# The low parts of the gated blocks: from GpSimd to VectorE, one unit behind the high parts

## The chip, the cores and the metric

The kernel runs on the 8 cores of one Trainium2 chip, one program on all of them, each core with its own share of the latent columns. There is no exchange between cores. The metric is the device time of the slowest core in microseconds (us); a run's time is compared with runs of the kernel before on the same chip.

## The reference

Two layers of a diffusion backbone on 512 latent tokens (a grid of 8 x 64) and 256 context tokens, width 1024, float32. Layer 0 mixes with a gated convolution, layer 1 with neighbourhood attention; each layer ends with a squared-ReLU MLP. Cut to what the change touches:

```python
def short_conv_mixer(h, w_in, w_conv, w_out):
    b_gate, c_gate, v = jnp.split(h @ w_in, 3, axis=-1)
    return (b_gate * depthwise_conv_centred(c_gate * v, w_conv)) @ w_out

def squared_relu_mlp(h, w1, w2):
    return jnp.square(jax.nn.relu(h @ w1)) @ w2
...
for i in range(DEPTH):
    h = modulate(rmsnorm(x, norm1_g[i]), sh1, sc1)
    y = short_conv_mixer(...) if i % 2 == 0 else neighbourhood_attention_mixer(...)
    x = x + gt1 * y
    x = x + gt2 * squared_relu_mlp(modulate(rmsnorm(x, norm2_g[i]), sh2, sc2), mlp_w1[i], mlp_w2[i])
```

The shifts, scales and gates (`sh1`, `sc1`, `gt1`, ...) come from `silu(c) @ ada_w`, six vectors per layer, for the latent tokens' `c` and for the context's `c_ctx`.

## The kernel before

A core holds its tokens (latent columns with neighbours, and the context) as 440 to 456 columns, channels on the 128 partitions. The weights stream through as units of 128 x 1024 words. Up to the start of attention a unit makes one block of 128 output channels: `narrow_units` runs 24 matmuls on TensorE, for each of 8 channel blocks k the products high x high, low weight x high and high weight x low. Every float32 operand is split for that into a high part (written in the type fp32r by ScalarE) and a low part (the rest, by a subtraction). For a weight, ScalarE's `split_hi` (L897) writes `w_hi` and VectorE's `split_lo` (L1121) writes `w_lo`, three units ahead of TensorE.

The units of layer 0 come in this order: 24 of the convolution's input (three for each channel block t: c_gate, v, b_gate), 8 of its output, then the MLP in four chunks of 16 units. In a chunk the first 8 units make hidden blocks (product, times `inv_rows` on VectorE at L1242, then ReLU and two squares on ScalarE, one into `g_hi` and one as plain float32 into `relu2`), and the next 8 multiply these blocks by the second matrix and add into the residual `x_kept` (VectorE, L1285).

The gated blocks that feed the convolution's output and the MLP's second matrix are split as well: `g_hi` by ScalarE, `g_lo` by GpSimd as soon as ScalarE is done (L559 for the convolution, 8 times; L564 for the MLP, 32 times, after `a_done`). The first unit that reads them waits block by block: before the third matmul of each k it waits for the `g_lo` of that k, so its 24th matmul waits for the last block's:

```python
for pass_, (split, act_) in enumerate(((WH, hi), (WL, hi), (WH, lo))):
    if ready and pass_ != 1:
        pe.wait_ge(ready[pass_ // 2], ready[2] + k + 1)
```

VectorE does per unit, in the order of the code: its part on the product (L1242 in the first half of a chunk), `split_lo` of the unit three ahead, and `ada_product` (L1135) once or twice, a multiply and sum of 128 x 1024 that makes the shift, scale and gate vectors alongside; some products end with a small sum (L1149). In the second half of a chunk the residual comes last. Each engine runs its own list in order; the lists are tied by semaphores only. GpSimd also clears a tile (L550), loads the attention's bias table and adds the mask to it (L552, L555), after the last block of the convolution.

Of the kernel before, what the change touches and what calls it, by code (L numbers as in the profile page):

```python
# [16 lines left out]
F32 = mybir.dt.float32  # L17
F32R = mybir.dt.float32r
ALU = mybir.AluOpType
# [5 lines left out]
KT = D // P  # L25
# [5 lines left out]
PAIRS = HEADS // 2  # L31
# [242 lines left out]
def build(nc, wts, adas, xh, xk, params, consts, rpb, out):  # L274
# [97 lines left out]
    with ExitStack() as es:  # L372
# [166 lines left out]
        @block.gpsimd  # L539
        def _(pool):  # L540
            pool.memset(ONES[:, :], 1.0).then_inc(ones_set, 1)
            pool.memset(EPSC[:, :], EPS).then_inc(ones_set, 1)
            pool.memset(CSI[:, :, :], 0.0).then_inc(ones_set, 1)


            for u in range(U_V):
                if u == U_CONV_OUT + 1:

                    pool.wait_ge(ada_mm, KT)
                    pool.memset(QQ[:, :, :], 0.0).then_inc(q_zero, 1)  # L550

                    pool.dma_start(BT[:, :, :], rpb).then_inc(rpb_in, 16)  # L552
                    pool.wait_ge(rpb_in, 16)
                    pool.wait_ge(tables_in, 16)
                    pool.tensor_tensor(BT[:, :, :], BT[:, :, :], free(MASK, [[0, PAIRS], [1, LK]]), ALU.add).then_inc(masked, 1)  # L555
                if 3 <= u <= U_CONV_OUT and u % 3 == 0:
                    t = u // 3 - 1
                    pool.wait_ge(g_hi, t + 1)
                    pool.tensor_tensor(GL[:, t, :], GF[:, t % 2, :], GH[:, t, :].bitcast(F32), ALU.subtract).then_inc(g_lo, 1)  # L559
                elif u >= U_MLP0 and (u - U_MLP0) % (2 * KT) < KT:  # L560
                    i, s = divmod(u - U_MLP0, 2 * KT)

                    pool.wait_ge(a_done, i * KT + s + 1)
                    pool.tensor_tensor(GL[:, s, :], AA[:, s % 2, :], GH[:, s, :].bitcast(F32), ALU.subtract).then_inc(g_lo, 1)  # L564

            pool.wait_ge(hl_done, 3 * KT)
            src = free(X[:, 0, QFIRST:QFIRST + 1], [[TOK, KT], [KCOLS, ROWS], [1, QCOLS]])
            pool.tensor_copy(XQ[:, :, :].rearrange("p k (r c) -> p k r c", r=ROWS), src).then_inc(hq_done, 1)
            pool.wait_ge(hq_done, 1)
            pool.wait_ge(am_set, 2)  # L570
            pool.tensor_tensor(HQ[:, :, :], XQ[:, :, :], free(AM[:, 2, 0, 0:1], [[1, KT], [0, NQ]]), ALU.mult).then_inc(hq_done, 1)
            pool.wait_ge(hq_done, 2)
            pool.wait_ge(*freed(("inv", 2)))
            rows = HQ[:, :, :].rearrange("p k (r c) -> p k r c", r=ROWS)
            pool.tensor_tensor(rows, rows, free(INV[:, QFIRST:QFIRST + 1], [[0, KT], [KCOLS, ROWS], [1, QCOLS]]), ALU.mult)\
                .then_inc(hq_done, 1)
            pool.wait_ge(hq_done, 3)
            pool.wait_ge(ada_set, len(ADA_TILES) // KT + KT - 1)
            pool.tensor_tensor(HQ[:, :, :], HQ[:, :, :], free(ADA[:, 1, 0, 0:1], [[1, KT], [0, NQ]]), ALU.add).then_inc(hq_done, 1)
# [536 lines left out]
        def _(dve):  # L1116
# [122 lines left out]
            def times_inverse(dst, src, n):  # L1239

                dve.wait_ge(*freed(("inv", n)))
                dve.tensor_tensor(dst, src[:, 0:TOK + 2], INV[:, :], ALU.mult).then_inc(dve_free, 1)  # L1242

            def conv(u):
                t, role = divmod(u, 3)
                if role == 1:
                    dve.wait_ge(units_done, u + 1)
                    dve.wait_ge(*freed(("unit", u - 1)))
                    if t >= 2:
                        dve.wait_ge(y_done, 2 * t - 2)  # L1250
                    dve.tensor_tensor(UU[:, t % 2, 1:LH + 1], bank(("unit", u))[:, 0:LH], CS[:, t % 2, 0:LH], ALU.mult)\
                        .then_inc(u_mul, 1)
                    dve.tensor_tensor(UU[:, t % 2, LH + 2:TOKH + 2], bank(("unit", u))[:, LH:TOKH], CS[:, t % 2, LH:TOKH],
                                      ALU.mult).then_inc(dve_free, 1)

                    ends = free(UU[:, t % 2, 1:2], [[EDGE_STEP, NEDGE]])
                    dve.wait_ge(*freed(("unit", u)))
                    dve.wait_ge(u_mul, t + 1)
                    dve.tensor_tensor(ends, ends, PAR[:, PC_EDGE:PC_EDGE + NEDGE], ALU.mult).then_inc(u_done, 1)
                elif role == 2:  # L1260
                    y = YY[:, t % 2, 0:UPAD - 2]
                    dve.wait_ge(y0_done, t + 1)
                    for tap in (1, 2):
                        if tap == 2:
                            dve.wait_ge(y_done, 2 * t + 1)
                        col = PC_CW + KT * tap + t
                        dve.scalar_tensor_tensor(y, UU[:, t % 2, tap:tap + UPAD - 2], PAR[:, col:col + 1], y,
                                                 ALU.mult, ALU.add).then_inc(y_done, 1)
                    dve.wait_ge(y_done, 2 * t + 2)
                    dve.wait_ge(units_done, u + 1)  # L1270
                    if t >= 2:
                        dve.wait_ge(g_lo, t - 1)
                    b_gate = bank(("unit", u))
                    dve.tensor_tensor(grid(GF[:, t % 2, 0:LK]), grid(b_gate[:, 0:LH])[:, :, 1:KCOLS + 1],
                                      grid(YY[:, t % 2, 0:LH])[:, :, 1:KCOLS + 1], ALU.mult).then_inc(dve_free, 1)
                    dve.tensor_tensor(GF[:, t % 2, LK:TOK], b_gate[:, LH:TOKH], YY[:, t % 2, LH + 1:TOKH + 1], ALU.mult)\
                        .then_inc(gf_done, 1)
# [19 lines left out]
            def unit(u):  # L1297
                if u < U_CONV_OUT and (u % 3 == 1 or u == U_CONV_OUT - 1):

                    conv(u)  # L1300
                if U_MLP0 <= u < U_V and (u - U_MLP0) % (2 * KT) < KT:
                    i, s = divmod(u - U_MLP0, 2 * KT)
                    dve.wait_ge(units_done, u + 1)
                    if i or s >= 2:
                        dve.wait_ge(a_done, i * KT + s - 1)
                    times_inverse(RV[:, s % 2, :], bank(("unit", u)), 1)
                elif U_K <= u < U_OUT:
                    p = u - U_K
                    dve.wait_ge(units_done, u + 1)
                    if p >= 2:  # L1310
                        dve.wait_ge(k_done, p - 1)
                    else:
                        dve.wait_ge(vt_done, PAIRS)
                    times_inverse(RW[p % 2][:, :], bank(("unit", u)), 2)
                if u < FIRST:
                    split_lo(u + FIRST)
                elif u > FIRST:
                    split_lo(split_next(u))
                for op in ada_order(u):
                    ada_product(op)  # L1320
                if u < U_CONV_OUT:
                    if u % 3 == 2 and u < U_CONV_OUT - 1:
                        conv(u)
                elif u < U_MLP0:
                    s = u - U_CONV_OUT
                    if s == 0:
                        scale_terms(1, 0, PC_N2, 32)
                    if s == KT - 1:
                        shift_columns(1)
                    if s:  # L1330
                        add_square(1, s - 1, TOK)
                    residual(u, s, 16, (xk_in, 16))
                    if s >= HALF:
                        scaled_lo(1, s - HALF)
                elif u < U_V:
                    i, s = divmod(u - U_MLP0, 2 * KT)
                    if s >= KT:
                        if i == 0:
                            dve.wait_ge(ada_set, groups_done[0])
                        if i == CHUNKS - 1 and s == KT:  # L1340
                            scale_terms(2, 1, PC_N1 + KT, 8)
                            shift_columns(2)
                        if i == CHUNKS - 1 and s > KT:
                            add_square(2, s - KT - 1, TOK)
                        residual(u, s - KT, 40, freed(("unit", u - 2 * KT if i else U_CONV_OUT + s - KT)))
                        if i == CHUNKS - 1 and s >= KT + HALF:
                            scaled_lo(2, s - KT - HALF)
                elif u < U_Q:
                    if (u - U_V) % 4 == 3:
                        v_copies((u - U_V) // 4)  # L1350
# [290 lines left out]
```

## Time and profile before

| what | value |
|---|---|
| median of 3 runs | 711.5 us (710.11 to 711.62) |
| the profiled execution | 711.94 us |
| its span on the slowest core (core 2) | 710.2 us (all cores 707.5 to 710.2) |
| TensorE busy | 694.0 us, 98% of the span |
| VectorE busy | 456.5 us, 64% |
| ScalarE busy | 271.1 us, 38% |
| GpSimd busy | 63.1 us, 9% |
| TensorE clock granted, mean | 0.989 of full speed |

The span runs from a core's first to its last instruction; the execution's time is 1.74 us longer than it. Matmuls overlap, so a matmul's own duration (about 0.36 us) is longer than the step from one to the next (about 0.20 us). In the rows below PE is TensorE, DVE VectorE, ACT ScalarE, POOL GpSimd; L727 is the line of the matmuls of `narrow_units`.

### The profile page before, as it was taken

How to read it: one execution, taken by the hardware profiler on the slowest of the kernel's cores; microseconds unless marked ns; L12 is line 12 of the kernel's file. 1: busy time of each engine (PE TensorE's matmuls, PEld its weight loads, DVE VectorE, ACT ScalarE, POOL GpSimd, SP SyncE). 2: the span in 40 equal slices, each digit the busy share in tenths (PEclk: the TensorE clock that was granted, in tenths of full speed). 3: DMA queues.
4: the chain of work that ended last, by engine and by line, in shares of the span. 5: the costliest groups of instructions: out<-in, count | busy, mean ns of one | idle time of the engine just before them, and what ended most of it. 6: DMA issues, size and time to landing. Idle time of an engine off the chain costs nothing.

```text
span 710.2 us, 9797 instructions; the slowest of 8 cores (707.5 to 710.2 us)
## 1 busy us (share of the span) xinstructions
PE 694.0 (98%) x3678; PEld 587.0 (83%) x3678; DVE 456.5 (64%) x784; ACT 271.1 (38%) x457; POOL 63.1 (9%) x54
## 2 busy tenths in 40 slices
PE   5999999999999999999999999999999999999996
PEld 3688899999999999999999999999999689754333
DVE  4467999999968898669955897575642445430002
ACT  5423242334537521652145423564323534312111
POOL 0000100103003200220012100220020000000000
PEclk9799999999999999999999999999999999999998
DMA  8998687978536587358867899734259865899970
GB/s 241 335 310 255 198 240 209 304 209 258 170 90 194 164 241 232 119 178 237 228 188 222 241 325 312 195 117 131 89 161 336 234 219 148 249 325 334 323 251 15
DMA packets 42958, 156.61 MB, mean 221 GB/s; under 512 B 4768, under 2 KB 5152, under 8 KB 42784
## 3 DMA queue, kind: packets, MB, share of 16 engines
q1 hardware_dynamic: 42768, 155.24, 71.3%
q0 software_dynamic: 144, 0.75, 0.4%
q8 instruction: 29, 0.48, 0.3%
q14 instruction: 17, 0.14, 0.1%
HBM read 155.71 MB, written 0.26 MB: 220 GB/s over the span
## 4 chain that ended last, share of the span: by engine, by line
PE 91%; DMA 4%; DVE 3%; issue 1%; SPq 0%; ACT 0%; DVEq 0%; ACTq 0%
PE ps L727 66%; PE ps L766 10%; PE ps L748 5%; DMA ada_tiles<-adas 3%; PE ps L772 2%; DMA ada_pe<-adas 2%; PE ps L634 1%; DVE ada_products L1135 1%; PE ps L840 1%; PE ps L610 1%; PE ps L824 1%; PE ps L662 1%; PE ps L668 1%; PE ps L690 1%; DVE w_lo L1121 1%
## 5 line engine op out<-in xcount | busy, mean ns | idle before, releaser
L727 PE MATMUL ps<-h_hi,w_hi 128*128 128x442 f32 (+1 forms) x480 | 175.5, 368 | 1.4 <-DVE w_lo L1121 1.4
L727 PE MATMUL ps<-h_hi,w_lo 128*128 128x442 f32 (+1 forms) x480 | 174.4, 366 | 0.0
L727 PE MATMUL ps<-h_lo,w_hi 128*128 128x442 f32 (+1 forms) x480 | 174.0, 365 | 0.0
L1135 DVE CUSTOM_DVE_ANT_0 ada_products<-ada_tiles,silu_rows 128x1024 f32<-128x1024 f32 x128 | 165.9, 1296 | 5.2 <-DMA ada_tiles<-adas 2.3
L897 ACT ACTIVATE w_hi<-raw_own 128x1024 fp32r<-128x1024 f32 x105 | 109.7, 1051 | 116.6 <-PE ps L727 108.5
L1121 DVE TENSOR_TENSOR w_lo<-raw_own,w_hi 128x1024 fp32r<-128x1024 f32 x105 | 130.4, 1244 | 10.6 <-ACT w_hi L897 10.2
L727 PE MATMUL ps<-g_hi,w_hi 128*128 128x440 f32 x320 | 116.2, 363 | 0.0
L727 PE MATMUL ps<-g_hi,w_lo 128*128 128x440 f32 x320 | 116.1, 363 | 0.0
L727 PE MATMUL ps<-g_lo,w_hi 128*128 128x440 f32 x320 | 115.7, 362 | 0.0
L727 PEld LDWEIGHTS ps<-h_hi,w_hi 128*128 128x128 f32 x480 | 90.4, 189 | 10.2 <-issue 3.1
L727 PEld LDWEIGHTS ps<-h_lo,w_hi 128*128 128x128 f32 x480 | 90.6, 189 | 7.2
L727 PEld LDWEIGHTS ps<-h_hi,w_lo 128*128 128x128 f32 x480 | 90.5, 189 | 6.9 <-issue 0.2
L727 PEld LDWEIGHTS ps<-g_hi,w_hi 128*128 128x128 f32 x320 | 60.2, 188 | 4.0
L727 PEld LDWEIGHTS ps<-g_lo,w_hi 128*128 128x128 f32 x320 | 60.1, 188 | 4.2
L564 POOL TENSOR_TENSOR g_lo<-relu,g_hi 128x440 fp32r<-128x440 f32 x32 | 40.5, 1266 | 257.2 <-ACT relu L978 257.2
L727 PEld LDWEIGHTS ps<-g_hi,w_lo 128*128 128x128 f32 x320 | 60.0, 188 | 3.8
L1242 DVE TENSOR_TENSOR scaled_by_inverse<-ps,inv_rows 128x442 f32<-128x442 f32 x32 | 19.8, 618 | 60.6 <-PE ps L727 60.6
L974 ACT ACTIVATE relu<-scaled_by_inverse 128x184 f32<-128x184 f32 x64 | 27.2, 472 | 67.7 <-DVE scaled_by_inverse L1242 67.7
L1381 DVE TENSOR_TENSOR normed_queries<-ps,ada 128x256 f32<-128x256 f32 x4 | 1.7, 424 | 70.2 <-PE ps L772 70.2
L1285 DVE SCALAR_TENSOR_TENSOR x_kept<-ps,ada,x_kept 128x184 f32<-128x184 f32 x80 | 32.1, 441 | 15.2 <-PE ps L727 12.9
L1242 DVE TENSOR_TENSOR scaled_rows<-ps,inv_rows 128x442 f32<-128x442 f32 x16 | 9.7, 618 | 30.2 <-PE ps L727 22.6
L559 POOL TENSOR_TENSOR g_lo<-conv_g,g_hi 128x440 fp32r<-128x440 f32 x8 | 11.3, 1414 | 150.7 <-ACT g_hi L948 150.7
(187 smaller groups left out, 669.0 us busy)
## 6 DMA issues: line engine op xcount, KB each, us to landing
raw_own<-wts SPq DMA_DIRECT2D x120, 512.0 KB, 5.6
ada_tiles<-adas SPq DMA_DIRECT2D x80, 512.0 KB, 5.3
ada_pe<-adas SPq DMA_DIRECT2D x16, 512.0 KB, 18.4
raw_w<-wts SPq DMA_DIRECT2D x14, 512.0 KB, 14.0
raw_h<-wts SPq DMA_DIRECT2D x14, 512.0 KB, 15.2
raw_ada<-wts SPq DMA_DIRECT2D x12, 512.0 KB, 10.1
raw_g<-wts SPq DMA_DIRECT2D x9, 512.0 KB, 13.7
raw_x<-wts SPq DMA_DIRECT2D x9, 512.0 KB, 17.6
```

Source lines behind the costliest of these rows:

```text
L559: pool.tensor_tensor(GL[:, t, :], GF[:, t % 2, :], GH[:, t, :].bitcast(F32), ALU.subtract).then_inc(g_lo, 1)
L564: pool.tensor_tensor(GL[:, s, :], AA[:, s % 2, :], GH[:, s, :].bitcast(F32), ALU.subtract).then_inc(g_lo, 1)
L727: mm = pe.matmul(dst[:, 0:tok], narrow(split, u)[:, k, :], act_[:, k, 0:tok], start=(k == 0 and pass_ == 0), stop=(k == KT - 1 and pass_ = ...
L748: mm = pe.matmul(bank(("v", 4 * half + c))[:, 0:TOK + 2], wide(split, u)[:, kk, c * P:(c + 1) * P], h[:, k, 0:TOK + 2], start=(k == 0 and ...
L766: mm = pe.matmul(dst[kk * NQ:(kk + 1) * NQ, :], queries[:, k0 + kk, :], raw[:, kk, :], start=first, stop=last)
L772: mm = pe.matmul(dst[:, j * NQ:(j + 1) * NQ], src(j), STACK, start=True, stop=True, skip_group_check=True)
L897: act.activation(WH[:, u % SPLITS, :], RAWS[PLACE_OF[u][0]][:, :], ACT.Copy).then_inc(hi_done, 1)
L974: ins = act.activation(RR[:, s % 2, a:b], RV[:, s % 2, a:b], ACT.Relu, bias=RV[:, s % 2, TOK + cond:TOK + cond + 1])
L1121: dve.tensor_tensor(*lo_parts(u)).then_inc(lo_done, 1)
L1135: dve.tensor_tensor_reduce(JUNK[:, :], AR[:, n % ADA_SLOTS, :], CB[:, cond, :], 1.0, 0.0, ALU.mult, ALU.add, ACC[:, cond, tile:tile + 1]). ...
L1242: dve.tensor_tensor(dst, src[:, 0:TOK + 2], INV[:, :], ALU.mult).then_inc(dve_free, 1)
L1285: ins = dve.scalar_tensor_tensor(X[:, k, a:b], y[:, a:b], ADA[:, 0, cond, gate + k:gate + k + 1], X[:, k, a:b], ALU.mult, ALU.add)
```

## The change

GpSimd's list loses both `g_lo` branches. It now waits until TensorE has finished the convolution's input units and then does the clearing, the load and the mask at once. VectorE gets a function `gate_lo`, called in `unit(u)` right behind `split_lo` and ahead of the `ada_product`s. It does the same subtraction one unit later: for the convolution in the first unit of the next channel block, for hidden block s of the MLP in the unit after it, so for the eighth block in the first unit of the second half.

```diff
-            for u in range(U_V):
-                if u == U_CONV_OUT + 1:
...
-                if 3 <= u <= U_CONV_OUT and u % 3 == 0:
-                    t = u // 3 - 1
-                    pool.wait_ge(g_hi, t + 1)
-                    pool.tensor_tensor(GL[:, t, :], GF[:, t % 2, :], GH[:, t, :].bitcast(F32), ALU.subtract).then_inc(g_lo, 1)
-                elif u >= U_MLP0 and (u - U_MLP0) % (2 * KT) < KT:
-                    i, s = divmod(u - U_MLP0, 2 * KT)
-
-                    pool.wait_ge(a_done, i * KT + s + 1)
-                    pool.tensor_tensor(GL[:, s, :], AA[:, s % 2, :], GH[:, s, :].bitcast(F32), ALU.subtract).then_inc(g_lo, 1)
+            pool.wait_ge(units_done, U_CONV_OUT)
+            pool.wait_ge(ada_mm, KT)
+            pool.memset(QQ[:, :, :], 0.0).then_inc(q_zero, 1)
...
+            def gate_lo(n, t, src):
+
+                dve.wait_ge(g_hi, n)
+                if n > KT:
+                    dve.wait_ge(a_done, n - KT)
+                dve.tensor_tensor(GL[:, t, :], src[:, t % 2, :], GH[:, t, :].bitcast(F32), ALU.subtract).then_inc(g_lo, 1)
...
                 elif u > FIRST:
                     split_lo(split_next(u))
+                if 3 <= u <= U_CONV_OUT and u % 3 == 0:
+                    gate_lo(u // 3, u // 3 - 1, GF)
+                elif U_MLP0 < u < U_V and 0 < (u - U_MLP0) % (2 * KT) <= KT:
+                    i, s = divmod(u - U_MLP0, 2 * KT)
+                    gate_lo(KT + i * KT + s, s - 1, AA)
                 for op in ada_order(u):
                     ada_product(op)
```

VectorE's list where the second half of the MLP's first chunk begins, before, from the eighth hidden block on (an ISA row is the adaptive product, its accumulator read or an empty instruction):

```order
L1242 TENSOR_TENSOR scaled_by_inverse<-ps,inv_rows 128x442 [waits act_free,a_done,units_done]
L1121 TENSOR_TENSOR w_lo<-raw_own_122,w_hi 128x1024 [waits hi_done]
L1135 ISA ada_products,ada_sums<-ada_tiles,silu_rows 128x1024 [waits ada_in2,ada_step]
L1135 ISA ada_sums 128x1
L1139 ISA [waits ada_step]
L1149 TENSOR_TENSOR ada<-ada_sums,params 128x1 x2
L1121 TENSOR_TENSOR w_lo<-raw_own_123,w_hi 128x1024 [waits hi_done]
L1135 ISA ada_products,ada_sums<-ada_tiles,silu_rows 128x1024 [waits ada_in3,ada_step]
```

The same place of the change, where line numbers are those of the new file:

```order
L1231 TENSOR_TENSOR scaled_by_inverse<-ps,inv_rows 128x442 [waits act_free,a_done,units_done]
L1110 TENSOR_TENSOR w_lo<-raw_own_122,w_hi 128x1024 [waits hi_done]
L1238 TENSOR_TENSOR g_lo<-relu_76,g_hi 128x440 [waits a_done,g_hi]
L1124 ISA ada_products,ada_sums<-ada_tiles,silu_rows 128x1024 [waits ada_in2,ada_step]
L1124 ISA ada_sums 128x1
L1128 ISA [waits ada_step]
L1138 TENSOR_TENSOR ada<-ada_sums,params 128x1 x2
L1110 TENSOR_TENSOR w_lo<-raw_own_123,w_hi 128x1024 [waits hi_done]
L1238 TENSOR_TENSOR g_lo<-relu_76,g_hi 128x440 [waits a_done,g_hi]
L1124 ISA ada_products,ada_sums<-ada_tiles,silu_rows 128x1024 [waits ada_in3,ada_step]
```

Two `g_lo` rows have come in: the seventh block's behind the first `w_lo`, and the eighth block's, which the second half needs last, behind an adaptive product and a second `w_lo`.

VectorE's list in the convolution, at the end of the first channel block, before:

```order
L1274 TENSOR_TENSOR conv_g<-ps,conv_y 128x184 [waits units_done,y_done]
L1276 TENSOR_TENSOR conv_g<-ps,conv_y 128x256
L1121 TENSOR_TENSOR w_lo<-raw_own_123,w_hi 128x1024 [waits hi_done]
L1135 ISA ada_products,ada_sums<-ada_tiles,silu_rows 128x1024 [waits ada_in3,ada_step]
L1135 ISA ada_sums 128x1
```

and of the change:

```order
L1270 TENSOR_TENSOR conv_g<-ps,conv_y 128x184 [waits units_done,y_done]
L1272 TENSOR_TENSOR conv_g<-ps,conv_y 128x256
L1110 TENSOR_TENSOR w_lo<-raw_own_123,w_hi 128x1024 [waits hi_done]
L1238 TENSOR_TENSOR g_lo<-conv_g,g_hi 128x440 [waits g_hi]
L1124 ISA ada_products,ada_sums<-ada_tiles,silu_rows 128x1024 [waits ada_in3,ada_step]
L1124 ISA ada_sums 128x1
```

One row has come in, between `w_lo` and the adaptive product; the lists of TensorE, ScalarE and SyncE are the same as before.

## Rows read from the trace of the kernel before

**Rows 1.** Busy time by stretch: length, then PE, PEld, DVE, ACT, POOL, granted clock, DMA.

```profile
79.00:85.00 6.00, 4.91 (x25) 4.15 (x24) 5.89 (x11) 2.14 (x4) 0.53 (x1) 1.00 0.97 291
...
206.00:510.00 304.00, 304.00 (x1515) 284.92 (x1514) 225.33 (x359) 133.46 (x214) 40.53 (x32) 1.00 0.67 198
510.00:710.00 200.00, 193.63 (x1022) 132.01 (x1020) 60.11 (x123) 59.28 (x118) 4.83 (x4) 0.99 0.73 232
```

**Rows 2.** The chain that ended last, one piece: start, us, what.

```profile
80.75 120.46 PE ps L727 x588
```

**Rows 3.** Waits of TensorE, whole span: total us, times, longest.

```profile
PE ps L727 <- DVE w_lo L1121: 1.4, 2, 1.1
```

**Rows 4.** Timeline 71 to 81 us (DVE, POOL, PE): start, us, instruction, idle before.

```profile
71.30 1.22 DVE L1121 TENSOR_TENSOR w_lo<-raw_own,w_hi 128x1024 fp32r<-128x1024 f32 x1
72.07 1.44 POOL L559 TENSOR_TENSOR g_lo<-conv_g,g_hi 128x440 fp32r<-128x440 f32 x1 [70.84 <-ACT g_hi L948]
72.43 2.16 DVE L1135 CUSTOM_DVE_ANT_0 ada_products<-ada_tiles,silu_rows 128x1024 f32<-128x1024 f32 x1
...
79.28 0.37 PE L727 MATMUL ps<-h_lo,w_hi 128*128 128x456 f32 x1
79.38 1.22 DVE L1121 TENSOR_TENSOR w_lo<-raw_own,w_hi 128x1024 fp32r<-128x1024 f32 x1
80.75 0.45 PE L727 MATMUL ps<-h_hi,w_hi 128*128 128x456 f32 x1 [1.09 <-DVE w_lo L1121]
```

**Rows 5.** Timeline 89 to 91 us (DVE, PE): the tenth unit's low part and first matmul.

```profile
89.16 1.22 DVE L1121 TENSOR_TENSOR w_lo<-raw_own,w_hi 128x1024 fp32r<-128x1024 f32 x1
...
90.75 0.37 PE L727 MATMUL ps<-h_hi,w_hi 128*128 128x456 f32 x1
```

**Rows 6.** Timeline 161 to 165 us (DVE, PE): start of the convolution's output units.

```profile
161.05 3.29 DVE L1121 TENSOR_TENSOR w_lo<-raw_own,w_hi 128x1024 fp32r<-128x1024 f32 x2
...
164.80 0.36 PE L727 MATMUL ps<-g_lo,w_hi 128*128 128x440 f32 x1
```

**Rows 7.** Timeline 317 to 322 us (DVE, ACT, POOL, PE): second chunk, second half begins.

```profile
317.72 1.22 DVE L1121 TENSOR_TENSOR w_lo<-raw_own,w_hi 128x1024 fp32r<-128x1024 f32 x1
318.86 1.22 DVE L1135 CUSTOM_DVE_ANT_0 ada_products<-ada_tiles,silu_rows 128x1024 f32<-128x1024 f32 x1
...
320.13 1.05 DVE L1149 TENSOR_TENSOR ada<-ada_sums,params 128x8 f32<-128x8 f32 x2
321.10 1.21 DVE L1121 TENSOR_TENSOR w_lo<-raw_own,w_hi 128x1024 fp32r<-128x1024 f32 x1
...
319.67 1.04 ACT L897 ACTIVATE w_hi<-raw_own 128x1024 fp32r<-128x1024 f32 x1
...
319.84 1.24 POOL L564 TENSOR_TENSOR g_lo<-relu,g_hi 128x440 fp32r<-128x440 f32 x1 [3.60 <-ACT relu L978]
...
321.60 0.36 PE L727 MATMUL ps<-g_lo,w_hi 128*128 128x440 f32 x1
```

**Rows 8.** Timeline 397 to 399 us (DVE, PE): the same place of the third chunk.

```profile
397.30 0.97 DVE L1149 TENSOR_TENSOR ada<-ada_sums,params 128x8 f32<-128x8 f32 x1
398.19 1.21 DVE L1121 TENSOR_TENSOR w_lo<-raw_own,w_hi 128x1024 fp32r<-128x1024 f32 x1
...
398.77 0.36 PE L727 MATMUL ps<-g_lo,w_hi 128*128 128x440 f32 x1
```

**Rows 9.** Timeline of DVE, two places: an addition of 128x440, a small sum.

```profile
190.31 0.61 DVE L1168 TENSOR_TENSOR square_sums<-square_sums,squares 128x440 f32<-128x440 f32 x1
...
247.57 0.22 DVE L1149 TENSOR_TENSOR ada<-ada_sums,params 128x1 f32<-128x1 f32 x2
```

**Rows 10.** Groups by line: busy us, mean ns, idle before and releaser.

```profile
L1267 DVE SCALAR_TENSOR_TENSOR conv_y<-conv_u,params,conv_y 128x457 f32<-128x457 f32 x16 | 11.1, 694 | 0.4
...
L1366 DVE TENSOR_SCALAR probs<-probs,softmax_small 128x440 f32<-128x440 f32 x8 | 3.6, 449 | 0.3
...
L555 POOL TENSOR_TENSOR bias<-bias,consts 128x1472 f32<-128x1472 f32 x1 | 4.2, 4186 | 8.7 <-DMA bias<-rpb 8.7
```

More of the change, by code:

```diff
@@ L543, in _ @@
             pool.memset(CSI[:, :, :], 0.0).then_inc(ones_set, 1)
-            for u in range(U_V):
-                if u == U_CONV_OUT + 1:
[L549 to L555, printed above, removed]
-                if 3 <= u <= U_CONV_OUT and u % 3 == 0:
-                    t = u // 3 - 1
-                    pool.wait_ge(g_hi, t + 1)
-                    pool.tensor_tensor(GL[:, t, :], GF[:, t % 2, :], GH[:, t, :].bitcast(F32), ALU.subtract).then_inc(g_lo, 1)
-                elif u >= U_MLP0 and (u - U_MLP0) % (2 * KT) < KT:
-                    i, s = divmod(u - U_MLP0, 2 * KT)
-                    pool.wait_ge(a_done, i * KT + s + 1)
-                    pool.tensor_tensor(GL[:, s, :], AA[:, s % 2, :], GH[:, s, :].bitcast(F32), ALU.subtract).then_inc(g_lo, 1)
+            pool.wait_ge(units_done, U_CONV_OUT)
+            pool.wait_ge(ada_mm, KT)
+            pool.memset(QQ[:, :, :], 0.0).then_inc(q_zero, 1)
+            pool.dma_start(BT[:, :, :], rpb).then_inc(rpb_in, 16)
+            pool.wait_ge(rpb_in, 16)
+            pool.wait_ge(tables_in, 16)
+            pool.tensor_tensor(BT[:, :, :], BT[:, :, :], free(MASK, [[0, PAIRS], [1, LK]]), ALU.add).then_inc(masked, 1)
             pool.wait_ge(hl_done, 3 * KT)
```

## The prediction

> **What bounds the kernel now.** I read the busy time by stretch first. Through the whole MLP of layer 0, from 206 to 510 us, TensorE is busy for 304.00 of 304 us at full clock; VectorE has 225.33, GpSimd 40.53 [rows 1]. The reader is to see that nothing can be won there and anything that makes TensorE wait is lost. The chain that ended last says the same of the convolution: one piece of matmuls runs from 80.75 us for 120.46 us [rows 2]. The list of TensorE's waits then gives what VectorE costs it: the matmuls of L727 waited twice, 1.4 us in all, each time for `w_lo`, and no row names `g_lo` [rows 3]. So from the convolution on the kernel is bound by TensorE with two small holes, both at the start of the convolution, and the change is worth what it does to those holes plus what new ones it opens.
>
> The timelines show the two places. Around 72 us the adaptive product of VectorE takes 2.16 us where another takes 1.22 [rows 4, 7]; it began while GpSimd was in its `g_lo` subtraction (72.07 to 73.51) and ended 1.1 us behind it. 6 us later the `w_lo` that ends at 80.60 lets TensorE go at 80.75, after 1.09 us idle [rows 4]. At the start of the MLP's second half the timeline shows the deadline: the 24th matmul, which needs the eighth block's `g_lo`, starts at 321.60 us, and GpSimd is done at 321.08, only 0.52 us ahead [rows 7].
>
> **The price of one low part on VectorE.** The trace has no such subtraction on VectorE. The nearest row is an addition of the same 128x440, also from two SBUF inputs: 0.61 us [rows 9]. In VectorE's list the next instruction starts before the last one's modelled end: `w_lo` at 317.72 lasts 1.22, its successor starts at 318.86, so a step is 0.08 us shorter than a duration [rows 7]. I take 0.53 us for a step and 0.61 to the end. Bounds: 0.449 from a one-input operation on 128x440, 0.694 from a three-operand one on 128x457 [rows 10].
>
> **What the change gives.** In the convolution GpSimd's subtraction cost VectorE 2.16 - 1.22 = 0.94 us each time; doing the work itself costs 0.53. So each channel block frees 0.41 us of VectorE. Only the first reaches TensorE, as it lies ahead of the `w_lo` at 79.38: TensorE starts at 80.34 instead of 80.75, **-0.41 us**. The `g_hi` that VectorE now needs there was done when GpSimd began at 72.07, and VectorE comes at 72.43, so there is no wait. Later blocks only add slack: the tightest is unit 10, whose `w_lo` ends at 90.38 for a matmul at 90.75 [rows 5].
>
> The Trainium skill, Perfetto Trace Analysis, section Optimizing Scalar/DVE Operations, says that offloading from a saturated VectorE to GpSimd may make sense, and warns that the two share a port, so that it might not help. The rule's first half speaks against this change: VectorE here is busy for 5.89 of 6 us [rows 1]. By it the early term would be a loss, as in the second rival below; the stretched 2.16 us row bears out the warning instead, and the sum goes by the row.
>
> **What the change costs.** The eighth block of each MLP chunk. Before, GpSimd took it at once. Now VectorE must first do the `w_lo` at 317.72, then the seventh block's `g_lo` (+0.53), the adaptive product, the small sum, another `w_lo`, and only then the eighth block's `g_lo`. In the second chunk, by rows 7: that second `w_lo` started at 321.10. The new subtraction pushes it by 0.53. The small sum in front of it took 320.13 to 321.10 under GpSimd's subtraction; undisturbed such a pair takes 0.22 [rows 9], a step of about 0.20, so 0.77 comes back. It starts at 321.10 + 0.53 - 0.77 = 320.86, just behind the high part that it needs (ScalarE is done at 320.71 [rows 7], so a quicker VectorE could gain no more than 0.15 here). The `g_lo` starts 1.14 later at 322.00 and ends at 322.61.
>
> What TensorE loses to a wait I calibrate at 80.75: idle until 0.15 after the end of `w_lo`, and the first matmul takes 0.45 instead of 0.37 [rows 4], so 0.15 + 0.08 = 0.23. Lost: 322.61 + 0.23 - 321.60 = **1.24 us**. The first chunk has the same list and gives the same. In the third and fourth the small sum is a single one: 0.89 from its start to the next [rows 8], undisturbed half of a pair, 0.10, so 0.79 comes back: 398.19 + 0.53 - 0.79 = 397.93; 397.93 + 1.14 + 0.61 + 0.23 = 399.91 against 398.77, **1.14 us** each. Together 2 x 1.24 + 2 x 1.14 = **4.76 us**.
>
> **What costs nothing.** The first seven blocks of a chunk: they are read a whole unit or more later, and VectorE fits one more 0.53 in (225.33 busy of 304 us [rows 1]). The convolution's eighth block: VectorE's two `w_lo` from 161.05 took 3.29 with GpSimd between; 2 x 1.22 - 0.08 alone, so to 163.41, then `g_lo` to 164.02 and 0.15 to the release, against a matmul at 164.80 [rows 6]: 0.63 us of cover; without it the rest would be a fifth hole. GpSimd's clearing, load and mask come sooner; the mask's 4.19 us [rows 10] hold VectorE as before, in the output units, under a lead of three units of `w_lo`. Were that cover gone, it would cost up to those 4.19 us. `split_lo` stays ahead of `gate_lo`, so no weight comes later for the instruction itself; queued behind the waiting `gate_lo` are adaptive products, which TensorE does not wait for.
>
> **Sum.** 4.76 - 0.41 = +4.35 us. The profiled execution would go from 711.94 to 716.3; it stands 0.44 us above the median of the runs, so against 711.5 the forecast is **715.9 us**, 0.6% slower.
>
> **Rivals.**
> *Faster: VectorE is simply quicker.* The subtraction ends in 0.61 where GpSimd takes 1.24 [rows 7]. If the eighth block met no queue it would be done earlier than before, only the -0.41 is left, and the time is 711.1; with both holes of rows 3 closed 710.1. It decides at the 24th matmul: `g_lo` would have to start by 321.60 - 0.15 - 0.61 = 320.84. Against it: the list puts a `w_lo`, a product and a second `w_lo` ahead, of which the last starts only at 320.86. Chance 5%. The Trainium skill, Perfetto Trace Analysis, section Optimizing GPSIMD Operations, speaks for this rival: prefer other engines, GpSimd is generally slower. By that rule the time falls; the trace agrees on the single operation, not on its place in the queue.
>
> *Slower still: no relief.* If the 2.16 us row had another cause than GpSimd, each block of the convolution costs VectorE 0.53 more: the hole at 80.75 grows by 0.53, and unit 10, with 90.75 - 90.38 - 0.15 = 0.22 us of room, opens another of 0.31. The early term is +0.84 and the time 711.5 + 4.76 + 0.84 = 717.1. Against it: 0.94 is what is left of GpSimd's 1.44 us when VectorE gets there. 6%.
>
> *Given back later.* From 510 us TensorE idles 6.4 us [rows 1]; if it waited there for something that does not move with it, a transfer, the 4.76 us would vanish: 711.1 to 711.5. Against it: `w_lo` is the only row of L727 and those late steps follow TensorE's own products. 4%.
>
> **How the numbers follow.** The forecast has 83%, the rivals 5, 6 and 4, and 2 is left for a larger loss. One run of this kernel tells about 0.2% from no change (its three runs lie 1.5 us apart). The forecast's own range: with 0.449 the two subtractions of each chunk are 0.16 shorter, 1.3 us in all, and the early gain 0.16 larger; with 0.694 they are 0.08 longer, 0.7 us, and the early gain 0.08 smaller; with half the spread of the runs (0.75) on either side that is 713.7 to 717.4. The release's 0.23, read from one wait, is worth 0.9 if it were nothing. For 8 in 10 I take a part of that at the low end and the second rival with most of that half spread at the high end: 713.4 to 717.8. Faster 5%, same 5%, slower 90%.
>
> **What would show it.** Right: four new waits of TensorE for `g_lo` of about 1.0 to 1.2 us at the 24th matmul of the second halves; the hole at 80.75 smaller by 0.4; no adaptive product of about 2.16 in the convolution; `g_lo` on VectorE at 0.61. The clock should stay at full level, as it did around the 1.09 us hole (1.00 from 79 to 85 us [rows 1]). Wrong: no wait for `g_lo`, because the eighth block is early; waits for `w_lo` within the convolution; or a changed length of the stretch behind 510 us.

## The result, and the profile after

Both kernels ran in turn on one chip: the median went from 710.28 to **714.86 us**. The ratio, which compares the means (710.74 and 714.82), is 1.0057 with a 95% interval of 1.0041 to 1.0073, so 4.1 us slower (2.9 to 5.2). The forecast was +4.35 us; the absolute figure of 715.9 lies 1.0 us above the median, as the kernel before ran 1.2 us faster here than the 711.5 us that the forecast was added to. The profiled execution took 714.61 us with a span of 712.8 us, on core 7.

In one of the five runs of the changed kernel (799.96 us, left out of the ratio), and on the chips where all but the last of the experiments below ran, in the kernel before run beside them too, TensorE's clock was lowered for parts of the span on one or both dies, so of these experiments only stretches free of that are read and no total times.

The page's busy line and two groups, of the kernel after (line, operation, count, then busy us, mean ns and idle before; L716 was L727, L1124 was L1135):

```profile
PE 693.5 (97%) x3678; PEld 586.2 (82%) x3678; DVE 463.4 (65%) x824; ACT 271.0 (38%) x457; POOL 10.8 (2%) x14
...
L1124 DVE CUSTOM_DVE_ANT_0 ada_products<-ada_tiles,silu_rows 128x1024 f32<-128x1024 f32 x128 | 156.2, 1220 | 2.9 <-DVE ada_sums L1124 2.0
...
L1238 DVE TENSOR_TENSOR g_lo<-relu,g_hi 128x440 fp32r<-128x440 f32 x32 | 19.5, 609 | 0.0
```

GpSimd fell from 63.1 to 10.8 us busy, while VectorE rose only from 456.5 to 463.4 for 40 more subtractions of 0.61 us, because the adaptive products average 1220 ns now (1296 before, over all 128: 9.7 us less together), the small sums behind them fell from 9.3 to 3.7 us, and each added subtraction overlaps its successor by 0.08. An engine that got more work and is busy for barely longer says that its old work was being stretched. Between 60 and 165 us seven products took 2.15 to 2.18 us before, on every core; now none takes more than 1.23.

TensorE's waits of the kernel after, whole span, in answer to [rows 3] (us in total, times, longest):

```profile
PE ps L716 <- DVE g_lo L1238: 3.3, 4, 0.8
...
PE ps L623 <- DVE w_lo L1110: 0.2, 1, 0.2
```

Four waits for `g_lo`, where [rows 3] had none, and on this core no wait of `narrow_units` for `w_lo`. Busy time by stretch, in answer to [rows 1], with the columns of those rows:

```profile
206.00:510.00 304.00, 300.75 (x1493) 280.47 (x1492) 235.35 (x389) 131.85 (x212) 0.00 (x0) 1.00 0.62 197
510.00:712.00 202.00, 196.29 (x1035) 134.44 (x1034) 61.09 (x125) 59.43 (x119) 4.82 (x4) 0.99 0.71 230
```

The MLP's 304 us hold 3.25 us of idle TensorE where they held none, at full clock. From the end of the MLP's last second half to the end of the span both traces take 199.9 to 200.5 us, by core: nothing is given back there.

The place itself, in answer to [rows 7]: the second chunk of the kernel after (VectorE, ScalarE, TensorE: start, us, instruction, idle before).

```profile
317.13 1.22 DVE L1110 TENSOR_TENSOR w_lo<-raw_own,w_hi 128x1024 fp32r<-128x1024 f32 x1
...
318.26 0.61 DVE L1238 TENSOR_TENSOR g_lo<-relu,g_hi 128x440 fp32r<-128x440 f32 x1
...
318.79 1.22 DVE L1124 CUSTOM_DVE_ANT_0 ada_products<-ada_tiles,silu_rows 128x1024 f32<-128x1024 f32 x1
...
320.06 0.24 DVE L1138 TENSOR_TENSOR ada<-ada_sums,params 128x8 f32<-128x8 f32 x2
...
320.21 1.22 DVE L1110 TENSOR_TENSOR w_lo<-raw_own,w_hi 128x1024 fp32r<-128x1024 f32 x1
...
320.80 0.36 PE L716 MATMUL ps<-g_hi,w_lo 128*128 128x440 f32 x1
321.35 0.61 DVE L1238 TENSOR_TENSOR g_lo<-relu,g_hi 128x440 fp32r<-128x440 f32 x1
...
322.01 0.46 PE L716 MATMUL ps<-g_lo,w_hi 128*128 128x440 f32 x1 [0.85 <-DVE g_lo L1238]
...
322.31 0.36 PE L716 MATMUL ps<-g_hi,w_hi 128*128 128x440 f32 x1
```

Read it backwards. The 24th matmul was due one step of 0.20 behind the one at 320.80, so at 321.00, and starts at 322.01; it takes 0.10 longer than the others, so the next is at 322.31 where 321.20 was due. Lost: 1.11 us. The list of waits says only 0.85, since it counts from the modelled end of the matmul before (321.16). The small sums that took 1.05 us under GpSimd's subtraction take 0.24.

The third chunk of the kernel after, in answer to [rows 8]:

```profile
398.33 0.16 DVE L1138 TENSOR_TENSOR ada<-ada_sums,params 128x8 f32<-128x8 f32 x1
398.42 1.22 DVE L1110 TENSOR_TENSOR w_lo<-raw_own,w_hi 128x1024 fp32r<-128x1024 f32 x1
...
399.56 0.61 DVE L1238 TENSOR_TENSOR g_lo<-relu,g_hi 128x440 fp32r<-128x440 f32 x1
...
400.23 0.47 PE L716 MATMUL ps<-g_lo,w_hi 128*128 128x440 f32 x1 [0.78 <-DVE g_lo L1238]
```

The second halves of the four chunks, from their first matmul to the next unit's, took 38.46 us each before, on every core. After, on core 7, they take 39.55, 39.57, 39.51 and 39.52: losses of 1.09, 1.11, 1.05 and 1.06, together **4.31 us** (4.31 to 4.35 by core).

The early hole, in answer to [rows 4]. Whether a core has it depends on when the tile of one adaptive product lands: VectorE stands idle for that transfer, and then works back to back up to the `w_lo` of unit 8. Core 2 waited equally long for it in both traces. Of the kernel before:

```profile
61.16 1.23 DVE L1135 CUSTOM_DVE_ANT_0 ada_products<-ada_tiles,silu_rows 128x1024 f32<-128x1024 f32 x1 [2.33 <-DMA ada_tiles<-adas]
```

and of the kernel after:

```profile
59.03 1.23 DVE L1124 CUSTOM_DVE_ANT_0 ada_products<-ada_tiles,silu_rows 128x1024 f32<-128x1024 f32 x1 [2.34 <-DMA ada_tiles<-adas]
...
70.30 0.61 DVE L1238 TENSOR_TENSOR g_lo<-conv_g,g_hi 128x440 fp32r<-128x440 f32 x1
70.83 1.22 DVE L1124 CUSTOM_DVE_ANT_0 ada_products<-ada_tiles,silu_rows 128x1024 f32<-128x1024 f32 x1
...
76.83 1.22 DVE L1110 TENSOR_TENSOR w_lo<-raw_own,w_hi 128x1024 fp32r<-128x1024 f32 x1
...
78.19 0.45 PE L716 MATMUL ps<-h_hi,w_hi 128*128 128x456 f32 x1 [0.66 <-DVE w_lo L1110]
```

From that product to the `w_lo` VectorE took 79.38 - 61.16 = 18.22 us before ([rows 4]) and takes 76.83 - 59.03 = 17.80 after: 0.42 us less, and the hole shrank from 1.09 to 0.66 us. The other cores' pairs are 18.19 to 18.22 and 17.78 to 17.80. Where the tile came earlier, as on core 7, there is no hole to shorten.

### The profile page after: what moved, and what is told of

Read it like the earlier page. It is cut to its first block, busy times and chain, and to the rows that moved or that the text cites. A ratio compares the mean times of both kernels' runs of the same rounds, so it can differ in the third digit from the quotient of the medians.

```text
span 712.8 us, 9830 instructions; the slowest of 8 cores (710.7 to 712.8 us)
## 1 busy us (share of the span) xinstructions
PE 693.5 (97%) x3678; PEld 586.2 (82%) x3678; DVE 463.4 (65%) x824; ACT 271.0 (38%) x457; POOL 10.8 (2%) x14
## 4 chain that ended last, share of the span: by engine, by line
PE 92%; DVE 4%; DMA 1%; issue 1%; ACT 1%; SPq 0%; DVEq 0%; ACTq 0%
PE ps L716 66%; PE ps L755 10%; PE ps L737 5%; PE ps L623 2%; PE ps L761 2%; DMA x_with_neighbours<-xh 1%; PE ps L599 1%; PE ps L829 1%; DVE w_lo L1110 1%; DVE ada_products L1124 1%; PE ps L813 1%; DVE g_lo L1238 1%; PE ps L657 1%; ACT h_hi L929 1%; PE ps L679 1%
## 5 line engine op out<-in xcount | busy, mean ns | idle before, releaser
L716 PE MATMUL ps<-h_hi,w_hi 128*128 128x442 f32 (+1 forms) x480 | 175.3, 368 | 0.0
L716 PE MATMUL ps<-h_hi,w_lo 128*128 128x442 f32 (+1 forms) x480 | 174.3, 366 | 0.0
L716 PE MATMUL ps<-h_lo,w_hi 128*128 128x442 f32 (+1 forms) x480 | 173.9, 365 | 0.0
L1124 DVE CUSTOM_DVE_ANT_0 ada_products<-ada_tiles,silu_rows 128x1024 f32<-128x1024 f32 x128 | 156.2, 1220 | 2.9 <-DVE ada_sums L1124 2.0
L1110 DVE TENSOR_TENSOR w_lo<-raw_own,w_hi 128x1024 fp32r<-128x1024 f32 x105 | 131.4, 1253 | 11.2 <-ACT w_hi L886 10.8
L716 PE MATMUL ps<-g_lo,w_hi 128*128 128x440 f32 x320 | 116.1, 363 | 3.3 <-DVE g_lo L1238 3.3
L716 PE MATMUL ps<-g_hi,w_hi 128*128 128x440 f32 x320 | 116.1, 363 | 0.0
L716 PE MATMUL ps<-g_hi,w_lo 128*128 128x440 f32 x320 | 116.1, 363 | 0.0
L716 PEld LDWEIGHTS ps<-h_hi,w_hi 128*128 128x128 f32 x480 | 90.3, 189 | 8.1 <-issue 1.0
L716 PEld LDWEIGHTS ps<-h_lo,w_hi 128*128 128x128 f32 x480 | 90.5, 189 | 7.2
L716 PEld LDWEIGHTS ps<-h_hi,w_lo 128*128 128x128 f32 x480 | 90.5, 188 | 6.9 <-issue 0.2
L716 PEld LDWEIGHTS ps<-g_lo,w_hi 128*128 128x128 f32 x320 | 60.0, 188 | 8.9 <-DVE g_lo L1238 4.7
L716 PEld LDWEIGHTS ps<-g_hi,w_hi 128*128 128x128 f32 x320 | 60.2, 188 | 4.0
L716 PEld LDWEIGHTS ps<-g_hi,w_lo 128*128 128x128 f32 x320 | 60.0, 188 | 3.8
L761 PEld LDWEIGHTS ps<-consts,sums 128*128 128x128 f32 x96 | 11.5, 191 | 9.8 <-issue 7.3
L1238 DVE TENSOR_TENSOR g_lo<-relu,g_hi 128x440 fp32r<-128x440 f32 x32 | 19.5, 609 | 0.0
```

What stands on the lines that cost most here:

```text
L716: mm = pe.matmul(dst[:, 0:tok], narrow(split, u)[:, k, :], act_[:, k, 0:tok], start=(k == 0 and pass_ == 0), stop=(k == KT - 1 and pass_ = ...
L761: mm = pe.matmul(dst[:, j * NQ:(j + 1) * NQ], src(j), STACK, start=True, stop=True, skip_group_check=True)
L1110: dve.tensor_tensor(*lo_parts(u)).then_inc(lo_done, 1)
L1124: dve.tensor_tensor_reduce(JUNK[:, :], AR[:, n % ADA_SLOTS, :], CB[:, cond, :], 1.0, 0.0, ALU.mult, ALU.add, ACC[:, cond, tile:tile + 1]). ...
L1238: dve.tensor_tensor(GL[:, t, :], src[:, t % 2, :], GH[:, t, :].bitcast(F32), ALU.subtract).then_inc(g_lo, 1)
```

## The experiments

**Theory:** the loss is the place of the eighth block's `g_lo` in VectorE's list, behind a second weight's low part; the work itself costs nothing. **Rivals:** VectorE's added work costs wherever it stands; the convolution's blocks bear part of the loss; a larger delay grows the loss by just its own length; and, for the early gain, the 2.16 us product is stretched by something else than GpSimd's subtraction.

### The eighth block ahead of the weight's low part

All 40 low parts stay on VectorE; in the first unit of a chunk's second half `gate_lo` comes before `split_lo`:

```diff
+                if U_MLP0 < u < U_V and (u - U_MLP0) % (2 * KT) == KT:
+                    gate_lo(2 * KT + (u - U_MLP0) // (2 * KT) * KT, KT - 1, AA)
                 if u < FIRST:
                     split_lo(u + FIRST)
...
-                elif U_MLP0 < u < U_V and 0 < (u - U_MLP0) % (2 * KT) <= KT:
+                elif U_MLP0 < u < U_V and 0 < (u - U_MLP0) % (2 * KT) < KT:
```

> All 40 low parts on VectorE; in the first unit of a chunk's second half the eighth block's g_lo stands ahead of w_lo instead of behind it. In the changed kernel's second chunk it would start at 320.21 instead of 321.35 and end at 320.82, the matmul that needs it is due at 321.00. Theory (queue): no wait of more than 0.1 us at the chunk middles, time 0.4 to 0.8 us below the kernel before. Rival (load): still about 4 us above before.

> All forty low parts on VectorE with the eighth block of a chunk taken ahead of the weight's low part, once more, for its time on an undisturbed clock. My theory: second halves of 38.46 us as before the change and 0.42 us less of VectorE's work ahead of the convolution's eighth unit, so 0.2 to 0.8 us below the kernel before. The rival that VectorE's added work costs something wherever it stands: 1 to 4 us above the kernel before.

In the first of these runs the second halves at full clock took 38.45 and 38.46 us. The later one could be timed: 710.58 against 710.82 us, ratio 0.9998 (0.9989 to 1.0007). Its second chunk, core 0:

```profile
317.13 1.22 DVE L1124 CUSTOM_DVE_ANT_0 ada_products<-ada_tiles,silu_rows 128x1024 f32<-128x1024 f32 x1
...
318.40 0.24 DVE L1138 TENSOR_TENSOR ada<-ada_sums,params 128x8 f32<-128x8 f32 x2
...
318.56 0.61 DVE L1238 TENSOR_TENSOR g_lo<-relu,g_hi 128x440 fp32r<-128x440 f32 x1
...
319.09 1.22 DVE L1110 TENSOR_TENSOR w_lo<-raw_own,w_hi 128x1024 fp32r<-128x1024 f32 x1
...
319.35 0.36 PE L716 MATMUL ps<-g_lo,w_hi 128*128 128x440 f32 x1
```

and its MLP:

```profile
206.00:510.00 304.00, 304.00 (x1516) 284.68 (x1514) 238.23 (x398) 133.36 (x215) 0.00 (x0) 1.00 0.68 199
```

`g_lo` is done at 319.17, 0.18 us ahead of its matmul, the 24th, and TensorE is busy for 304.00 of 304 us again, with the same subtractions on VectorE. So the place was the loss, all of it; the rival of 1 to 4 us is out. The gain over the kernel before that I expected did not show: the interval, -0.8 to +0.5 us, allows a part of it and also none. This version beats the changed kernel and equals the one before. Its trace does not settle why: early holes of 0.5 to 0.7 us are left on three cores, by when the tile lands, and the slowest core (0, 707.9 us) has one of 0.52, but core 1 without any takes 707.7.

### The eighth block behind the adaptive products

The other way: the same `gate_lo` call placed behind the loop over `ada_product` of that unit.

```diff
                 for op in ada_order(u):
                     ada_product(op)
+                if U_MLP0 < u < U_V and (u - U_MLP0) % (2 * KT) == KT:
+                    gate_lo(2 * KT + (u - U_MLP0) // (2 * KT) * KT, KT - 1, AA)
```

> The changed kernel with the eighth block's g_lo one step later still: behind the adaptive products of the second half's first unit (two in chunks 1 to 3, none in chunk 4). Theory (what TensorE waits is what stands ahead of that g_lo on VectorE): each of the first three waits grows by two products, 2 x 1.26 = 2.5 us, the fourth stays; 3 x 2.5 = 7.6 us above the changed kernel, about 11.7 above the kernel before (722 to 723 us where before stands at 710.5 to 711.5). Rival (the wait has a fixed size or another cause): at most 1 us above the changed kernel.

Core 0; the first chunk's wait (start, us, instruction, idle), one matmul at each clock behind it, then the clock by stretch (length, PE, PEld, DVE, ACT, POOL, granted clock, DMA):

```profile
251.67 0.47 PE L716 MATMUL ps<-g_lo,w_hi 128*128 128x440 f32 x1 [3.52 <-DVE g_lo L1238]
251.98 0.36 PE L716 MATMUL ps<-g_hi,w_hi 128*128 128x440 f32 x1
...
253.24 0.57 PE L716 MATMUL ps<-g_lo,w_hi 128*128 128x440 f32 x1
```

```profile
252.66:256.07 3.41, 3.41 (x11) 3.08 (x10) 3.08 (x5) 0.64 (x1) 0.00 (x0) 0.50 0.86 287
256.10:287.17 31.07, 31.07 (x156) 29.13 (x156) 27.77 (x49) 6.37 (x6) 0.00 (x0) 1.00 0.73 205
```

This second half took 43.78 us, 5.32 more than 38.46. The matmul was due at 247.99: 3.68 us late, and 0.10 for the slow first one. The other 1.54 us are ten steps of 0.355 on average instead of 0.20: here the granted clock fell to 0.50, the 1.2 GHz level, about a microsecond after the wait, for 3.41 us. On core 3 the first chunk's wait of 3.5 us had no such stretch, and that second half took 42.24 us, 3.78 more: just the wait, 2.7 us longer than in the changed kernel for the two products (2.5 expected). The fourth chunk, with no product there, kept the 39.52 of the changed kernel.

Of the twelve second halves with this wait on cores 0 to 3, seven took 5.3 us more, one 5.0, three (with 6.83 us at 0.50) 6.2 to 6.5, and one 3.8. On this chip the clock also fell to 0.81 for 15 us at a time, but in none of these twelve, and the doubled run below, on the same chip, has such stretches and no 0.50 in its MLP. So a delay of 1 us cost its own length, but one of 3.5 us cost 5.3 in most places. The theory of the place stands; that the loss grows by the delay alone does not.

### The eighth block on GpSimd alone

VectorE makes 36; GpSimd takes the eighth block of each chunk as soon as ScalarE is done:

```diff
+            for i in range(CHUNKS):
+                pool.wait_ge(g_lo, 2 * KT + i * KT - 1)
+                pool.wait_ge(a_done, i * KT + KT)
+                pool.tensor_tensor(GL[:, KT - 1, :], AA[:, (KT - 1) % 2, :], GH[:, KT - 1, :].bitcast(F32), ALU.subtract).then_inc(g_lo, 1)
```

> 36 of the 40 low parts stay on VectorE; only the eighth block of each MLP chunk goes back to GpSimd, at once behind ScalarE. Theory (queue ahead of the eighth block): TensorE's four waits go or shrink to 0.3 us at most, since GpSimd took 1.24 us from 319.84 with its deadline at 321.60 and can be held by VectorE's product until about 320.5; time between 0.8 us below the kernel before and 0.5 above. Rival (the load of 40 more operations on VectorE): nearly all of the loss stays, 3.7 us or more above before.

Core 4, fourth chunk, at full clock:

```profile
492.15 1.22 DVE L1129 CUSTOM_DVE_ANT_0 ada_products<-ada_tiles,silu_rows 128x1024 f32<-128x1024 f32 x1
...
492.68 1.69 POOL L558 TENSOR_TENSOR g_lo<-relu,g_hi 128x440 fp32r<-128x440 f32 x1 [78.48 <-ACT relu L972]
...
493.42 0.97 DVE L1143 TENSOR_TENSOR ada<-ada_sums,params 128x8 f32<-128x8 f32 x1
...
494.42 0.47 PE L721 MATMUL ps<-g_lo,w_hi 128*128 128x440 f32 x1
```

The second half took 38.62 us, 0.16 more than before. GpSimd's subtraction, 1.24 us in [rows 7], started inside a product of VectorE and took 1.69: it ended 1.00 us behind that product's end (493.37). So the 0.52 us of lead that GpSimd had [rows 7] were lost: the matmul, due at 494.37, came 0.05 late and took 0.10 longer. GpSimd's price for the one urgent block is 0.16 us, against 1.1 behind VectorE's list and nothing ahead of it.

### One part of the change alone

First the convolution's 8 blocks on VectorE and the MLP's 32 on GpSimd (`gate_lo` called for the convolution alone, GpSimd's loop over the MLP's units kept); then the reverse.

> VectorE makes the convolution's 8 low parts, GpSimd the MLP's 32 as before the change. Theory (the loss is the eighth block's queue on VectorE at the four chunk middles, 4.3 us in the changed kernel's trace by the stretches of its second halves; the gain is the early one): no wait of TensorE for g_lo, adaptive products at 1.22 us in the convolution, time 0.4 to 0.8 us below the kernel before (ratio about 0.999). Rival (VectorE's extra load in the convolution costs, the rest is small): slower than before by 1 us or more.

> VectorE makes the MLP's 32 low parts one unit behind, GpSimd the convolution's 8 as before. Theory: the four waits stay (1.1 us each with the restart, 4.3 us together) and the early gain is gone, so 4.3 to 4.8 us above the kernel before, that is 0.2 to 0.8 above the changed kernel. Rival (the convolution's part carries the loss): at or below the kernel before.

Core 4, the fourth second half by stretch: with the convolution alone on VectorE, then with the MLP alone, and last TensorE's waits on core 7 of the latter:

```profile
490.00:528.46 38.46, 38.46 (x194) 36.04 (x193) 24.46 (x43) 18.79 (x33) 1.24 (x1) 1.00 0.38 116
```

```profile
492.39:531.91 39.52, 38.73 (x194) 35.97 (x192) 24.90 (x45) 18.65 (x33) 0.00 (x0) 1.00 0.37 114
```

```profile
PE ps L718 <- DVE g_lo L1240: 2.7, 4, 0.9
```

The MLP's part alone gives the 39.52 us of the whole change, the convolution's alone leaves 38.46 and no wait for `g_lo`. The loss belongs to the MLP's blocks.

### The convolution's low parts twice

The kernel before, with GpSimd making each block of the convolution a second time, to double what it takes from VectorE:

```diff
-                    pool.tensor_tensor(GL[:, t, :], GF[:, t % 2, :], GH[:, t, :].bitcast(F32), ALU.subtract).then_inc(g_lo, 1)
+                    pool.tensor_tensor(GL[:, t, :], GF[:, t % 2, :], GH[:, t, :].bitcast(F32), ALU.subtract).then_inc(g_pre, 1)
+                    pool.wait_ge(g_pre, t + 1)
+                    pool.tensor_tensor(GL[:, t, :], GF[:, t % 2, :], GH[:, t, :].bitcast(F32), ALU.subtract).then_inc(g_lo, 1)
```

> The kernel before, but GpSimd makes each low part of the convolution twice in a row, with the same result. Theory (GpSimd's subtraction holds up VectorE's operations while it runs): the first adaptive product behind it takes 2.16 plus up to 1.24 us or its successor is held too, VectorE loses 0.9 to 1.3 us more per block, TensorE's early hole grows by about as much once and unit 10 opens a second one (0.2 us of room there): 1 to 2.5 us above the kernel before. Rival (the stretched product has another cause, such as its data's transfer): adaptive products at 2.16 us as before, time within 0.3 us of before.

Core 0, at full clock:

```profile
58.96 1.23 DVE L1137 CUSTOM_DVE_ANT_0 ada_products<-ada_tiles,silu_rows 128x1024 f32<-128x1024 f32 x1 [1.96 <-DMA ada_tiles<-adas]
...
69.86 1.44 POOL L559 TENSOR_TENSOR g_lo<-conv_g,g_hi 128x440 fp32r<-128x440 f32 x1 [68.63 <-ACT g_hi L950]
...
70.22 2.16 DVE L1137 CUSTOM_DVE_ANT_0 ada_products<-ada_tiles,silu_rows 128x1024 f32<-128x1024 f32 x1
...
71.38 2.01 POOL L561 TENSOR_TENSOR g_lo<-conv_g,g_hi 128x440 fp32r<-128x440 f32 x1
...
72.43 2.04 DVE L1137 CUSTOM_DVE_ANT_0 ada_products<-ada_tiles,silu_rows 128x1024 f32<-128x1024 f32 x1
...
77.98 1.22 DVE L1123 TENSOR_TENSOR w_lo<-raw_own,w_hi 128x1024 fp32r<-128x1024 f32 x1
...
79.35 0.44 PE L729 MATMUL ps<-h_hi,w_hi 128*128 128x456 f32 x1 [1.92 <-DVE w_lo L1123]
```

A second product is stretched, to 2.04, and from the first product to the `w_lo` VectorE takes 77.98 - 58.96 = 19.02 us, 0.80 more than the 18.22 of the kernel before. So the stretch follows GpSimd's subtraction, and the rival without relief is out. Two more holes opened at full clock: 0.31 us at unit 10, as expected, and one of 1.36 us that was not, where the 24th matmul of the convolution's first output unit waits for the eighth block's second subtraction. The four instructions also take turns: the first product ends 1.08 us behind the first subtraction, the second subtraction 1.01 behind that product, the second product 1.08 behind that subtraction.

### Four repeats

The eighth block ahead (twice more), the convolution alone and the MLP alone were run again for their times:

> The kernel of the earlier run e3 once more, for its time on a chip whose clock is undisturbed. My theory: without the wait for the eighth block the second halves of the MLP take 38.46 us again, as before the change, and the convolution keeps what the change gave it there (99.2 instead of 99.2 to 101.3 us by core): 0.3 to 1.0 us below the kernel before. The rival that VectorE's added work costs something wherever it stands: 1 to 4 us above the kernel before.

> The kernel of the earlier run e1 once more, for its time. My theory: 0.3 to 1.0 us below the kernel before, and the same as with the eighth block first, since neither makes TensorE wait in the MLP. The rival that the MLP gains as well from low parts made at 0.61 instead of 1.24 us: this one 0.5 us or more behind the kernel with the eighth block first.

> The kernel of the earlier run e5 once more, for its time. My theory: four waits of 0.8 to 0.9 us, each with a small rest, so 4.2 to 4.8 us above the kernel before, and 4.8 to 5.4 above the one with the convolution alone on VectorE. The rival that the loss of the whole change came in part from the convolution: under 3.5 us above the kernel before.

> The kernel of run e3 a third time, for its time on a chip with an undisturbed clock. My theory: second halves of 38.46 us and a convolution without GpSimd's hold, so 0.3 to 1.0 us below the kernel before. The rival that VectorE's added work costs something wherever it stands: 1 to 4 us above the kernel before.

Their times beside the kernel before (773.77, 781.98 and 774.74 against 774.07; 771.28 against 770.28 us) decide nothing, for the reason given with the result, and no more do those of the earlier runs (the eighth block ahead 757.93, on GpSimd 759.00, the convolution alone 758.36 and the MLP alone 760.76 against 759.33; the eighth block behind 757.81 and the doubled run 741.96 against 742.32): what was expected of total times there was not tested. In stretches at full clock the second halves took 38.46 us with the eighth block ahead and with the convolution alone, 39.52 to 39.58 with the MLP alone.

## Why the prediction was right in sign and place, and where it missed in size

- **The sign and the place.** Four waits for `g_lo` at the 24th matmul, and none elsewhere, as forecast; the run with the eighth block ahead takes them away and with them the whole loss.
- **The term of 4.76 us was mis-sized; it measured 4.31.** Two steps of it failed in size. The release and slow first matmul, 0.23 by the one wait of [rows 4], were 0.05 + 0.10 in the second chunk (322.01 - 321.96, and 0.46 for 0.36) and 0.16 in the third: about 0.07 less in each of four places. The pair of small sums was taken as a step of 0.20; it is 0.15 (320.06 to 320.21), 0.05 less in two places, so the second `w_lo` and the `g_lo` behind it stood 0.05 us earlier. 4 x 0.07 + 2 x 0.05 = 0.38 of the 0.45; the single sum's step of 0.09 for 0.10 gives 0.02 more, and 0.05 is left over.
- **The price of a low part.** 0.61 us and a step of 0.53 (318.26 to 318.79), as taken from the addition [rows 9]; neither bound of [rows 10] came near.
- **The early term of -0.41 us.** VectorE's list is 0.42 shorter on each core. What failed is that this reaches the time: it does so only where the tile comes late, and the mean over the cores of TensorE's waits for `w_lo` there fell from 0.73 to 0.21 us (0.34 in the timed run with the eighth block ahead, where VectorE's list up to there is the same). The measured +4.1 us (2.9 to 5.2) is in line with 4.31 less some of that, but cannot tell how much. That the forecast of 4.35 lies so near is in part luck: the cost was put 0.45 too high, and a gain of 0.41 was taken off that need not reach the time.
- **What costs nothing.** The convolution's eighth block ended at 162.23 on core 7 for a matmul due at 163.11, and GpSimd's mask, at 168.75 for 3.65 us, held up nothing that TensorE waited for, though a `w_lo` that began within it took 3.47 there. VectorE waited once, 0.8 us, for ScalarE's `g_hi` within the convolution, which I had not foreseen; no matmul waited for it.
- **The rivals.** "VectorE is simply quicker" was right on the operation (0.61 against 1.24) and wrong on the queue: by the forecast's release of 0.15 the `g_lo` had to start 0.76 us ahead of the matmul's due time (0.66 by the measured 0.05), and it started 0.35 behind it (321.35 against 321.00). With the block ahead of the weight's low part it starts 0.79 ahead (318.56 against 319.35), and the loss is gone. "No relief" is excluded by the doubled run, and "given back later" by the unchanged 199.9 to 200.5 us.
- **Two pages beside the traces.** The Trainium skill, Perfetto Trace Analysis, section Optimizing Scalar/DVE Operations, holds that work may be offloaded from a saturated VectorE to GpSimd, with a warning on their shared port. The trace bears out the warning: in the convolution a subtraction done on GpSimd cost VectorE 0.94 us, done by VectorE itself 0.53. The Trainium skill, SBUF — State Buffer, section Who interferes with whom, says that a VectorE instruction with two SBUF inputs and a GpSimd one that reads SBUF take turns, the later one blocked until the earlier is through; the doubled run's lags of 1.08, 1.01 and 1.08 us agree in order, though each is a little shorter than the instruction's undisturbed 1.22 or 1.24 us.

## What to carry to other kernels

An operation that halves its own time by moving to a faster engine can still come later: count what stands ahead of it in that engine's list at the one block that is needed at once, and place that block first. Where TensorE is saturated, a lead of 0.5 us is a term of its own; each of these four waits cost what the operand came late plus 0.15 to 0.17 us. And look whether the engine that is relieved was holding another up: 40 subtractions of 0.61 us cost VectorE only 6.9 us more busy time here, on the slowest core of each trace.

## What was not expected of the hardware

- Waits of TensorE of 0.8 us (after the change) and of up to 1.92 us (the doubled run) were followed by a granted clock of 1.00; around 11 of 12 waits of 3.5 us, on cores 0 to 3 with the eighth block behind the products, it fell to 0.50 for 3.41 us, in three places twice as long. The fall began between 1.4 us before the end of the wait and 1.0 us behind it.
- Contention went both ways: GpSimd's 1.24 us subtraction took 1.69 when a product of VectorE was under way as it started, and 2.01 in the doubled run.
